# Gate rows of the output projections: broadcast by a matmul in place of a round trip through DRAM

## The edit

Before, ScalarE stored the gate columns to a DRAM tensor at q = 4 and at q = 7 loaded them back, repeated on all partitions. Now, for each of 512-feature halves (four of them where context tokens take part, else two), VectorE multiplies the identity by the gate columns, which makes a tile of four diagonal blocks; TensorE multiplies a matrix of ones with it, which puts the row on every partition of a PSUM bank (4 or 5); VectorE copies it to `gmB`. The matmuls stand at q = 2, 3 (and 4, 5). VectorE forms the diagonal of chunk c at the head of its step q = c + 2, and copies chunk c - 1 there.

```diff
-        gmcol = const("gmcol", [P, 2, KD])
+        gmcol = const("gmcol", [P, KD, 2])
...
+        diag = at("diag", R_HT + 46 * KIB, [P, 4, P])
...
-        gate_rows = {st: nc.dram_tensor(f"gate_rows_{st}", (2, D), F32).ap() for st in ("evo", "ffo0", "odo", "ffo1")}
...
+        def gate_chunks(tiles):
+
+            return [(s, half) for s in range(1 if tiles == LT else 2) for half in range(2)]
...
@@ out_pe @@
-                if q == 2 and before is not None:
-                    pe.wait_ge(S(before, "evac"), JF)
+                if 2 <= q < 2 + len(gate_chunks(tiles)):
+                    if q == 2 and before is not None:
+                        pe.wait_ge(S(before, "evac"), JF)
+                    pe.wait_ge(S(st, "diag"), since(st, "diag") + q - 1)
+                    nc.tensor.matmul(PS[:, 4 + q % 2, :], ones[:, :], diag[:, :, :].rearrange("p a b -> p (a b)"),
+                                     start=True, stop=True).then_inc(S(st, "row"), 1)
                 pe.wait_ge(S(st, "a_lo"), since(st, "a_lo") + q + 1)
@@ out_act @@
-                if q == 4:
-                    act.wait_ge(S(st, "gain"), since(st, "gain") + 1)
-                    act.dma_start(gate_rows[st][0:gate_sets(tiles)].rearrange("s (k p) -> p s k", p=P),
-                                  gmcol[:, 0:gate_sets(tiles), :], allow_slow_non_contiguous=True).then_inc(S(st, "gates"), 16)
-                if q == 7:
-                    act.wait_ge(S(st, "gates"), since(st, "gates") + 16)
-                    act.dma_start(gmB[:, 0:gate_sets(tiles), :],
-                                  gate_rows[st][0:gate_sets(tiles)].unsqueeze(0).to_broadcast([P, gate_sets(tiles), D]))\
-                        .then_inc(S(st, "gates"), 16)
@@ out_dve @@
-            nc.vector.tensor_tensor(gmcol[:, :, :].rearrange("p s k -> p k s"), modc[:, layer, gate * KD:(gate + 1) * KD, :],
-                                    ng[:, layer, 2 * which + 1, :].unsqueeze(2).to_broadcast([P, KD, 2]), ALU.mult)\
-                .then_inc(S(st, "gain"), 1)
+            nc.vector.tensor_tensor(gmcol[:, :, :], modc[:, layer, gate * KD:(gate + 1) * KD, :],
+                                    ng[:, layer, 2 * which + 1, :].unsqueeze(2).to_broadcast([P, KD, 2]), ALU.mult)
+            chunks = gate_chunks(tiles)
+
+            def gate_row(c):
+                if 1 <= c <= len(chunks):
+                    s, half = chunks[c - 1]
+                    dve.wait_ge(S(st, "row"), since(st, "row") + c)
+                    nc.vector.tensor_copy(gmB[:, s, half * 512:half * 512 + 512], PS[:, 4 + (c - 1) % 2, :])
+                if 0 <= c < len(chunks):
+                    s, half = chunks[c]
+                    dve.drain()
+                    nc.vector.tensor_tensor(
+                        diag[:, :, :], ident[:, :].unsqueeze(1).to_broadcast([P, 4, P]),
+                        gmcol[:, 4 * half:4 * half + 4, s:s + 1].to_broadcast([P, 4, P]), ALU.mult)\
+                        .then_inc(S(st, "diag"), 1)
...
-                elif t == 0:
-                    dve.wait_ge(S(st, "gates"), since(st, "gates") + 32)
...
             for q, (s, j, h, k) in enumerate(out_ktiles(kt)):
+                gate_row(q - 2)
```

More of the change, by code:

```diff
@@ L227, in build @@
         sems = {}
-        def gate_sets(tiles):
-            return 1 if tiles == LT else 2
+        def gate_chunks(tiles):
+            return [(s, half) for s in range(1 if tiles == LT else 2) for half in range(2)]
         NORMS = {"pre1": NT, "pre2": NT, "pre3": LT}
@@ L242, in adds @@
             kt, tiles = OUTS[stage]
-            return {"gain": 1, "gates": 32,
+            return {"diag": len(gate_chunks(tiles)), "row": len(gate_chunks(tiles)),
                     "a_hi": 2 * kt, "a_lo": 2 * kt, "a_used": 2 * kt, "acc": 2 * tiles, "ssq": 2 * tiles,
```

## What the kernel has to compute

```python
x_lat = x_lat + m_lat[2] * rmsnorm(o_lat, g_post1)
f_lat = conv_ffn(rmsnorm(x_lat, g_pre2) * (1 + m_lat[4]) + m_lat[3],
                 ffn_w_in[layer], ffn_conv_w[layer], ffn_conv_b[layer], ffn_w_out[layer])
x_lat = x_lat + m_lat[5] * rmsnorm(f_lat, g_post2)
if more:
    x_ctx = x_ctx + m_ctx[2] * rmsnorm(o_ctx, g_post1)
    ...
    x_ctx = x_ctx + m_ctx[5] * rmsnorm(f_ctx, g_post2)
```

## The kernel as it stood

| | |
|---|---|
| time, median of 3 runs | 1813.49 us (1812.04 to 1814.75) |
| profiled execution | 1813.49 us, span 1811.7 us |
| TensorE matmul busy | 1730.8 us (96%) |
| VectorE busy | 1105.0 us (61%) |
| ScalarE busy | 684.3 us (38%) |
| GpSimd busy | 182.6 us (10%) |
| granted TensorE clock | 0.995 |

### Profiler output for the unedited kernel

How to read it: one execution, slowest core, us unless ns; L and a number is a source line. 1 busy time by engine, 2 the same in 40 slices (tenths; PEclk the granted TensorE clock), 3 DMA queues, 4 the chain that set the end, 5 groups by cost and what they waited for, 6 DMA issues and landing times.

```text
span 1811.7 us, 23563 instructions
## 1 busy us (share of the span) xinstructions
PE 1730.8 (96%) x9250; PEld 1457.9 (80%) x9250; DVE 1105.0 (61%) x1638; ACT 684.3 (38%) x1123; POOL 182.6 (10%) x200
## 2 busy tenths in 40 slices
PE   5999999999999999999999999999989899999898
PEld 4777899777888888887878878779977788887676
DVE  5676777677576766644344678778755644444454
ACT  4343266543322122223243434454445422223342
POOL 1177400001200000000000210111210200000000
PEclk9999999999999999999999999999999999999999
DMA  9433100231243435422311122200023122222421
GB/s 365 160 114 103 40 1 1 68 121 45 105 151 129 151 131 206 170 98 70 93 70 70 47 96 73 89 2 1 1 70 105 47 93 96 110 96 93 105 95 68
DMA packets 37777, 169.93 MB, mean 94 GB/s; under 512 B 10416, under 2 KB 10928, under 8 KB 23216
## 3 DMA queue, kind: packets, MB, share of 16 engines
q1 hardware_dynamic: 29024, 163.60, 25.4%
q10 hardware_dynamic: 8656, 4.99, 1.0%
HBM read 166.45 MB, written 2.12 MB: 93 GB/s over the span
## 4 chain that ended last, share of the span: by engine, by line
PE 83%; DVE 8%; ACT 4%; issue 2%; DMA 1%; DVEq 1%; POOL 1%; ACTq 0%; SPq 0%
PE PS L293 12%; PE PS L297 12%; PE PS L295 12%; PE PS L583 7%; PE PS L585 7%; PE PS L584 7%; PE PS L1079 5%; PE PS L320 3%; PE PS L322 3%; PE PS L321 3%; PE PS L1064 2%; DVE w_lo L282 2%; DVE pre_tmp_pre L487 1%; DVE cat_od L2034 1%; ACT w_hi L276 1%
## 5 line engine op out<-in xcount | busy, mean ns | idle before, releaser
L293 PE MATMUL PS<-HT,w_hi 128*128 128x512 f32 (+1 forms) x1232 | 377.6, 355 | 11.7 <-DVE HT L493 6.1
L297 PE MATMUL PS<-HT,w_lo 128*128 128x512 f32 (+1 forms) x1232 | 370.2, 349 | 0.0
L295 PE MATMUL PS<-HT,w_hi 128*128 128x512 f32 (+1 forms) x1232 | 369.5, 348 | 0.0
L282 DVE TENSOR_TENSOR w_lo<-w_raw,w_hi 128x2048 fp32r<-128x2048 f32 x103 | 237.5, 2306 | 160.3 <-ACT w_hi L276 156.3
L583 PE MATMUL PS<-w_hi,a_ring 128*128 128x512 f32 x680 | 269.8, 397 | 24.6 <-DVE a_ring L655 14.4
L584 PE MATMUL PS<-w_lo,a_ring 128*128 128x512 f32 x680 | 266.0, 391 | 0.0
L293 PEld LDWEIGHTS PS<-HT,w_hi 128*128 128x128 f32 x1232 | 206.1, 189 | 54.2 <-issue 7.0
L276 ACT ACTIVATE w_hi<-w_raw 128x2048 fp32r<-128x2048 f32 x103 | 196.4, 1907 | 140.4 <-PEq L613 69.3
L295 PEld LDWEIGHTS PS<-HT,w_hi 128*128 128x128 f32 x1232 | 206.0, 189 | 31.0
L297 PEld LDWEIGHTS PS<-HT,w_lo 128*128 128x128 f32 x1232 | 206.0, 189 | 30.9
L951 DVE SCALAR_TENSOR_TENSOR yb<-PS,cws,yb 128x511 f32<-128x511 f32 (+1 forms) x132 | 83.2, 658 | 171.4 <-ACTq L917 168.0
(11 more groups left out here) (301 smaller groups left out, 2550.0 us busy)
## 6 DMA issues: line engine op xcount, KB each, us to landing
w_raw<-wpack SPq DMA_DIRECT2D x103, 1024.0 KB, 4.8
m_raw<-modu SPq DMA_DIRECT2D x80, 512.0 KB, 4.1
mod_raw<-modw SPq DMA_DIRECT2D x8, 1024.0 KB, 12.1
X<-x SPq DMA_DIRECT2D x1, 2048.0 KB, 8.8
out<-X SPq DMA_DIRECT2D x4, 512.0 KB, 2.6
X<-ctx SPq DMA_DIRECT2D x1, 1024.0 KB, 11.0
gmB<-gate_rows_evo ACTq DMA_DIRECT2D x1, 1024.0 KB, 7.3
gmB<-gate_rows_ffo ACTq DMA_DIRECT2D x1, 1024.0 KB, 4.7
```

The lines of the kernel that those rows point to most:

```text
L282: nc.vector.tensor_tensor(w_lo[r][:, :], w_raw[r][:, :], w_hi[r][:, :].bitcast(F32), ALU.subtract).then_inc(wl_ready, 1)
L293: nc.tensor.matmul(o, wh, xh, start=start, stop=False)
L295: nc.tensor.matmul(o, wh, xl, start=False, stop=False)
L297: last = nc.tensor.matmul(o, wl, xh, start=False, stop=stop)
```

## Forecast, written ahead of the run

TensorE was taken to set the pace in the four output projections. Twelve added matmuls at +10.4 us less 4.8 us given back made +5.6 us, 1819.0 us, range 1814.5 to 1823.5.

## Measured

Slower: a run takes 0.53% more time than it did.

| | before | after |
|---|---|---|
| time, median of 8 runs each | 1815.37 us (1812.04 to 1820.62) | 1825.61 us (1819.68 to 1828.90) |
| profiled execution, span | 1811.7 us | 1823.0 us |
| granted TensorE clock in it | 0.995 | 0.988 |
| TensorE matmul busy | 1730.8 us | 1750.0 us |
| VectorE busy | 1105.0 us | 1121.0 us |

The change made the kernel slower: ratio 1.0053, 95% interval 1.0036 to 1.0069, so about 9.6 us (0.0053 x 1815). With runs of the same kernel taken later beside others it was 1.0034 (1.0018 to 1.0051).

A forecast was written before the change was run, and what follows sets the result against it.

The forecast's parts named there:

- The matmuls were priced at 10.4 us: Four output projections: twelve full-fp32 matmuls of ones, 0.86 us each, ten with no free TensorE time, add 10.4 us in all.
- VectorE's diagonals and copies: Output projections: VectorE's other diagonals and copies, beyond those ahead of the latent third k tiles, fit its 2 us idle per k tile.
- The pause of the last projection: Last projection: removing the DMA wait gives back TensorE's 3.4 us pause plus about 1.4 us of slow matmuls, 4.8 us.
- Two matmuls and a diagonal: Third k tile, latent projections: matmuls fall in pauses, but VectorE's diagonal, about 0.7 us, precedes the awaited split; little is won.
- Slower by more than 0.2%: Whole kernel: the outcome slower by more than 0.2%, given chance 0.64.
- the road to "no measurable change": Small matmuls hide in waits, vanished pause returns all slow matmuls, no new wait: about +3 us, 1816.5 us; within 0.2% 0.31.

## Looking back

### Why the prediction missed: right sign and right main terms, without a fall of the clock and the spread of the base

**The main cause.** The change is slower because it puts twelve full-fp32 matmuls of 512 columns, 0.86 us each and 10.3 us in all, on the engine that sets the pace, to take away a DMA round trip of which only one wait was on the path. With the twelve matmuls alone added to the kernel before, and nothing else, it took 1827.69 us beside 1817.37 us, ratio 1.0057 (1.0039 to 1.0075), 10.4 us more. With the matmuls of the changed kernel cut to one pass, in fp32r, the ratio was 1.0007 (0.9996 to 1.0018) where the changed kernel has 1.0053 and, in runs beside these, 1.0034; there the first two projections grew by 1.3 and 0.9 us in place of 3.5. The Trainium skill, "FP8 and Floating Point Precision", TensorE Precision Notes, says that a true fp32 product makes four passes through the array; the traces agree, 0.86 us against 0.23 us for an fp32r pass of the same 512 columns.

**The matmuls were priced at 10.4 us: right.** In both traces of the changed kernel the first two projections grew by 3.4 to 3.6 us for four matmuls each, and the third by 1.8 to 1.9 us for two.

**VectorE's diagonals and copies were said to fit in its idle time: right, but for one place.** With the matmuls alone, the first two projections grew by the same 3.4 and 3.6 us as with VectorE's work. The place is the third k tile of the last projection, where TensorE already waited for VectorE's split.

**The pause of the last projection was to give back 4.8 us: right, a little more came back.** The kernel before let TensorE stand 3.40 us there, as ScalarE waited for the gate row to reach DRAM and rounded the weights late. With ScalarE taking the gate row up three k tiles later, and no other change, the kernel took 1810.19 us beside 1817.37 us, ratio 0.9961 (0.9946 to 0.9976), and the last projection was 5.2 us shorter in its profile: 3.56 us from start to start at the pause and 1.67 us of matmuls at half clock behind it, which the forecast had at 1.4. The wait for the DMA was the cause. The store of the gate columns took 10.7 to 13.7 us to land; the Trainium skill, "DMA: Bandwidth & Descriptors", Specifications, says that transfers under 512 B are done as read-modify-write. The profiles agree that the traffic taken out was of such small pieces: packets under 512 B fell from 10416 to 4144. That they were slow for this reason, no run here shows.

**Two matmuls and a diagonal were said to cost about 1.8 us in the last projection: wrong, they cost 3.5.** This is the step that failed. The last projection is 1.7 us shorter after the change, not 3.0, though 5.2 us were given back. The prediction saw that TensorE already stood 1.77 us ahead of the third k tile, and that the diagonal would come in front of the split it waits for, but priced that by the sum of durations alone. TensorE stood 1.95 us there, ran the matmul with ones, and the clock behind it was 1.2 GHz for some 3 us: records of 0.63 us in place of 0.39, 1.7 us lost. In effect the slow matmuls that went with the old pause came back at another one.

The clock fell there in both traces of the changed kernel and in that with one-pass matmuls; in the traces of before, of the gate row sent on later and of the twelve matmuls alone, which have no diagonal and a pause of 1.77 us there, it did not fall there, though in the last of these a matmul with ones stood right behind that pause. With the changed kernel's gate row of the last projection made two k tiles later, the pause was 1.77 us, the clock stayed at 2.4 GHz and the projection was 1.7 us shorter. That is one trace, and the time of that kernel (ratio 1.0036, 1.0022 to 1.0050) does not resolve it.

What the traces show, then, is the fall and its 1.7 us. That the diagonal brought it, by making the pause 0.18 us longer, is likely and not shown: in the last projection the clock fell behind 1.95 us in three traces of three and behind 1.77 us in none of four, but in the third projection, behind a pause of 1.94 to 1.96 us that all seven traces have, it fell in three of seven, and two executions with the same code there ended differently. The Trainium skill, "TensorE: Matmul & The Clock Gate", What's actually happening, says that the clock is gated by how busy the engine has been and that where it turns varies from run to run. These traces agree: each of these falls stands behind a pause, and the same pause did not always have one.

**The time, 1819.0 us in a range of 1814.5 to 1823.5, was too low.** The forecast was 1813.49 + 5.6, and the measured median of 1825.61 us is 6.6 us above it. 1.9 us of that is the base: before took 1815.37 us in the same comparison, so the change made 10.2 us by the medians. The changed work by itself makes +7.1 us in the four projections of either trace, 1.5 us more than the sum, most of it the step above. The last 3.1 us or so are not seen to be the change's; they lie within the interval of the ratio. The median of before over 22 later runs was 1817.37 us, 3.9 us above the three runs that the forecast started from. And one kernel spreads by 9 us with the clock: the changed one took 1819.7 to 1821.6 us at a mean granted clock of 0.994 and 1828.7 to 1829.4 us at 0.989; before took 1813.3 to 1813.4 us at 0.995 and 1820.2 to 1821.6 us at 0.990. A straight line through time against granted clock, for 33 executions of before and 26 of the changed kernel, puts the changed one 6.9 us higher at equal clock, an estimate that fits the 7.1 us of the traces. The range was drawn around the terms of the sum and left the spread of the base out. Whether the changed kernel also falls to half clock more often outside the projections is open; between its two traces that part differed by 3.4 us.

**The chances.** Slower by more than 0.2% was called the likeliest and came; the road to "no measurable change", in which the small matmuls hide in waits, was walked in one place only: added to the kernel before, the two of the last projection cost 0.7 us, because they filled 1.25 us of the pause for the DMA, which the changed kernel no longer has.

### What to carry to other kernels

The DMA round trip, whose data is wanted late, cost here only the wait of the engine that forwards it. Look for such a wait and move it (here by three k tiles, 7.1 us less by the medians, 5.2 us of it seen in the last projection) before paying with the engine that sets the pace. If a broadcast by matmul is wanted all the same, its number of passes is its price: in fp32r the ratio to before was 1.0007 (0.9996 to 1.0018), though the row is then rounded. Where work is put ahead of something that the pacing engine already waits for, look at the granted clock behind that wait as well as at its length.

### What the runs showed of the hardware

Pauses of nearly the same length had different ends. In the last projection TensorE stayed at 2.4 GHz behind 1.77 us in four traces of four, and ran at 1.2 GHz for about 3 us behind 1.95 us in three of three. In the third projection, behind 1.94 to 1.96 us, it fell in three of seven. So the length of one pause does not settle where the clock falls; each of these falls cost about 1.7 us. And a kernel that idles little still spreads by 0.5% with the granted clock of the execution, 0.988 to 0.995, so a forecast of 0.3% from one base of three runs needs a range that has the base's own spread in it.
